# RMS norm sums as columns instead of rows, broadcast by a diagonal product, and a modulation slab reduced earlier

## What was changed

`sum_squares` makes the squares the stationary operand and one column of ones the moving one, so the 256 sums come out as 2 columns of 128 tokens (one per partition) behind a product with `zero` that opens the bank. Variance, root, reciprocal and Newton step work on these 2 columns. VectorE then writes two 128x128 diagonal matrices, and TensorE multiplies them by ones into a new bank "ssNr", from which `scaled` reads the reciprocal roots for all 256 tokens. The two zero products of `keep_running` for norms 2 to 4 stand between the sums and this product; the 4, 4 and 6 that stood ahead of "pq0", "zq0" and "rt0" are gone. The dot products of modulation slab "ada1" are issued ahead of the first norm's VectorE work. The new bank entries shift the later banks of the plan.

```diff
--- before.py
+++ after.py
@@ -189,7 +189,7 @@
 
 def make_plan():
 
-    pl = [("ss1", "D", []), ("cq", "D", []), ("ckr", "D", ["in_small"]), ("lx0", "D", []), ("sscq", "D", [])]
+    pl = [("ss1", "D", []), ("ss1r", "D", []), ("cq", "D", []), ("ckr", "D", ["in_small"]), ("lx0", "D", []), ("sscq", "D", [])]
     pl += [(f"lx{i}", "D", [f"in_lx{i // 2}"] if i % 2 else []) for i in range(1, 4)]
     pl += [(f"qp{t}{i}", "A", []) for t in range(2) for i in range(2)]
     pl += [(f"kv{t}{i}", "D", ["qkv"] if (t, i) == (1, 1) else []) for t in range(2) for i in range(2)]
@@ -199,12 +199,12 @@
     pl += attention_plan("a", first_fill())
     pl += [(f"ya{i}", "D", ["o_attn"] if i == 3 else []) for i in range(4)]
     pl += [(f"xo{i}", "D", [f"w_out{i // 2}"] if i % 2 else []) for i in range(4)]
-    pl += [("ss2", "D", [])]
+    pl += [("ss2", "D", []), ("ss2r", "D", [])]
     pl += [("pq0", "A", []), ("ht0", "A", []), ("ht1", "A", []), ("sc0", "A", []), ("ht2", "A", []), ("ht3", "A", [])]
     for h in range(1, PH):
         pl += [(f"pq{h}", "A", [f"w_query{h // 2}"] if h % 2 else []), (f"sc{h}", "A", ["keys"] if h == PH - 1 else [])]
     pl += [(f"acc{i}", "D", []) for i in range(4)]
-    pl += [("ss3", "D", [])]
+    pl += [("ss3", "D", []), ("ss3r", "D", [])]
     pl += [(f"zq{t}", "A", []) for t in range(2)] 
     pl[-1] = (pl[-1][0], "A", ["in2_0"])
     pl += [("zk0", "D", []), ("zk1", "D", ["in2_1"]), ("zv0", "A", []), ("zv1", "A", ["in2_2"])]
@@ -214,7 +214,7 @@
     pl += [(f"wa{i}", "D", ["w_pa"] if i == 3 else []) for i in range(4)]
     pl += [(f"wb{i}", "D", ["w_pb"] if i == 3 else []) for i in range(4)]
     pl += [(f"xp{i}", "D", [f"w_o_2{i // 2}"] if i % 2 else []) for i in range(4)]
-    pl += [("ss4", "D", [])]
+    pl += [("ss4", "D", []), ("ss4r", "D", [])]
     pl += [("rt0", "D", []), ("rt1", "D", [])] + [(f"hu{i}", "A", []) for i in range(4)]
     pl += [("pos", "D", []), ("cnt", "D", [])]
     return pl
@@ -380,7 +380,7 @@
     dve_step = sem("dve_step")
     act_step = sem("act_step")
     zero_ready = sem("zero_ready")
-    silu_ready, square_ready = sem("silu_ready"), sem("square_ready")
+    silu_ready, square_ready, rstd_diag = sem("silu_ready"), sem("square_ready"), sem("rstd_diagonal_ready")
     var_ready, std_ready = sem("var_ready"), sem("std_ready")
     scaled_ready, h_ready = sem("scaled_ready"), sem("h_ready")
     trig_arg, trig_done = sem("trig_arg"), sem("trig_done")
@@ -654,10 +654,19 @@
         def sum_squares(name, n):
 
             b = begin(name)
+            nc.tensor.matmul(b[:, 0:TT], zero, ones[:, 0:TT], start=True, stop=False)
             for k in range(DC):
                 if k % 2 == 0:
                     pe.wait_ge(square_ready, 4 * n + k // 2 + 1)
-                last = nc.tensor.matmul(b[:, 0:T], ones, sqx[:, k, :], start=(k == 0), stop=(k == DC - 1))
+                for t in range(TT):
+                    last = nc.tensor.matmul(b[:, t:t + 1], sqx[:, k, t * P:(t + 1) * P], ones[:, 0:1], start=False,
+                                            stop=(k == DC - 1 and t == TT - 1))
+            done(last)
+            keep_running(f"{name}r", 2 if n else 0)
+            b = begin(f"{name}r")
+            pe.wait_ge(rstd_diag, n + 1)
+            for t in range(TT):
+                last = nc.tensor.matmul(b[:, t * P:(t + 1) * P], ones, newt[:, t * P:(t + 1) * P], start=True, stop=True)
             done(last)
 
         def attention(tag, hd, nth, fill):
@@ -720,6 +729,7 @@
             wait_emptied(pe, f"{tag}AT1")
 
         pe.wait_ge(consts_in, 32)
+        pe.wait_ge(zero_ready, 1)
         sum_squares("ss1", 0)
         w = slab3(8, A0)(slab("in_small"))
         pe.wait_ge(dots_done, 3)
@@ -812,7 +822,6 @@
                                             keys[:, 2 * h + p, :], start=True, stop=True)
             done(last)
 
-        keep_running("pq0", 4)
         query(0)
         def turn_tokens(i):
 
@@ -865,7 +874,6 @@
                 last = nc.tensor.matmul(b[:, :], hT[:, k, t * P:(t + 1) * P], w[:, k, :], start=(k == 0), stop=(k == DC - 1))
             done(last)
 
-        keep_running("zq0", 4)
         for n, kind in enumerate(("zq", "zk", "zv")):
             for t in range(TT):
                 token_tile(f"{kind}{t}", f"in2_{n}", t, fresh=2 if n == 0 and t == 0 else None)
@@ -894,7 +902,6 @@
 
 
         sum_squares("ss4", 3)
-        keep_running("rt0", 6)
         rt = [begin(f"rt{t}") for t in range(TT)]
         for k in range(DC):
             pe.wait_ge(h_ready, 24 + k + 1)
@@ -1095,7 +1102,7 @@
         A(crow[:, :], crow[:, :], ACT.Silu).then_inc(silu_ready, 1)
         act.wait_ge(x_in, 16)
         A(sqx[:, :, :], xT[:, :, :], ACT.Square).then_inc(square_ready, 4)
-        root(1, T)
+        root(NORMS["n1"], TT)
         modulated(0)
 
         act.wait_ge(trig_arg, 1)
@@ -1137,7 +1144,7 @@
         act.wait_ge(c_in, 32)
         A(crow[:, :], crow[:, :], ACT.Silu).then_inc(silu_ready, 1)
         squares(1)
-        root(NORMS["n2"], T)
+        root(NORMS["n2"], TT)
         modulated(1)
         def query_out(h):
 
@@ -1185,7 +1192,7 @@
 
 
         squares(2)
-        root(NORMS["n3"], T)
+        root(NORMS["n3"], TT)
         modulated(2)
         for t in range(TT):
             freed(A(qk2[:, t, 0:8, :], take(f"zq{t}")[:, :].rearrange("p (h d) -> p h d", h=8), ACT.Copy))
@@ -1204,7 +1211,7 @@
 
         attention_rest("b", HD2, 1, branch_gate)
         squares(3)
-        root(NORMS["n4"], T)
+        root(NORMS["n4"], TT)
         modulated(3)
         for i in range(4):
             freed(A(htok[:, i // 2, (i % 2) * 512:(i % 2 + 1) * 512], take(f"hu{i}")[:, :], ACT.Copy))
@@ -1291,14 +1298,20 @@
         def stream_norm(n, name, norm):
 
             b = take(name)
-            freed(name, V.tensor_scalar(var[:, 0:T], b[:, 0:T], 1.0 / D, EPS, ALU.mult, ALU.add))
+            freed(name, V.tensor_scalar(var[:, 0:TT], b[:, 0:TT], 1.0 / D, EPS, ALU.mult, ALU.add))
             V.nop().then_inc(var_ready, 1)
-            inverse_root(NORMS[norm], T)
+            inverse_root(NORMS[norm], TT)
+            for t in range(TT):
+                ins = V.tensor_scalar(newt[:, t * P:(t + 1) * P], ident, rst[:, t:t + 1], None, ALU.mult)
+            ins.then_inc(rstd_diag, 1)
 
         def scaled(n):
+
+            b = take(f"ss{n + 1}r")
             for c in range(DC):
-                V.scalar_tensor_tensor(out=hT[:, c, :], in0=xT[:, c, :], scalar=amul[:, n, c:c + 1], in1=rst[:, 0:T],
+                V.scalar_tensor_tensor(out=hT[:, c, :], in0=xT[:, c, :], scalar=amul[:, n, c:c + 1], in1=b[:, 0:T],
                                        op0=ALU.mult, op1=ALU.mult).then_inc(scaled_ready, 1)
+            freed(f"ss{n + 1}r", V.nop())
             dve.wait_ge(h_ready, DC * (n + 1))
 
         def amuls(n, gname):
@@ -1418,8 +1431,9 @@
         slab_dots("ada0")
         dve.wait_ge(consts_in, 32)
         dve.wait_ge(x_in, 16)
+        slab_dots("ada1")
         stream_norm(0, "ss1", "n1")
-        for i in range(1, 4):
+        for i in range(2, 4):
             slab_dots(f"ada{i}")
         mod_bias(0, 0)
         amuls(0, "norm1_g")
```

## What the kernel has to compute

```python
def rms_norm(x, g):
    y = x * lax.rsqrt(jnp.mean(x * x, axis=-1, keepdims=True) + EPS)
    return y * g

def block(x, c, ...):                       # twice, with weights of its own
    mod = silu(c) @ w_ada + b_ada           # [1024] @ [1024, 6144]
    shift1, scale1, gate1, shift2, scale2, gate2 = split(mod, 6)
    h = rms_norm(x, norm1_g) * (1 + scale1) + shift1
    ...                                     # attention and a second branch, merged into y
    x = x + gate1 * (y @ w_out)
    h2 = rms_norm(x, norm2_g) * (1 + scale2) + shift2
    x = x + gate2 * experts(h2)             # gathered rows, or routed experts
```

## The kernel as it stood

| | us |
|---|---|
| median of 3 runs | 1674.21 |
| lowest, highest | 1671.01, 1676.36 |
| profiled execution, time | 1670.97 |
| profiled execution, span | 1669.1 |

### One profiled run, no edit

One profiled execution on the slowest core, in us unless ns is written; L12 is line 12 of the kernel. 1 busy time (PEld: TensorE's weight loads), 2 busy tenths in 40 slices (PEclk: granted clock), 3 DMA queues, 4 the chain that ended last, 5 costly groups with the idle time before them and its releaser, 6 DMA issues.

```text
span 1669.1 us, 24508 instructions
## 1 busy us (share of the span) xinstructions
PE 1467.3 (88%) x9562; PEld 1171.9 (70%) x9562; DVE 876.1 (52%) x2227; ACT 470.5 (28%) x1253; POOL 286.2 (17%) x260
## 2 busy tenths in 40 slices
PE   2999999698989888888888899999999888888887
PEld 1888887598878888888778747888755444444444
DVE  6787756877777777777774546522342111111112
ACT  1152212344444444444444312210211111111111
POOL 0000000254444454444445100000000000000000
PEclk8999999899999999999999999999999999999999
DMA  9554786699999999999999986566579999999996
GB/s 388 228 202 152 302 350 242 268 421 421 418 420 411 421 419 421 415 421 421 417 419 417 375 348 256 198 266 238 201 303 400 429 428 429 428 428 428 428 429 268
DMA packets 61288, 595.76 MB, mean 357 GB/s; under 512 B 6928, under 2 KB 7312, under 8 KB 8464
## 3 DMA queue, kind: packets, MB, share of 16 engines
q1 hardware_dynamic: 24336, 326.12, 47.3%
q0 software_dynamic: 36864, 268.45, 38.9%
HBM read 593.50 MB, written 1.05 MB: 356 GB/s over the span
## 4 chain that ended last, share of the span: by engine, by line
PE 52%; DMA 33%; DVE 11%; issue 2%; ACT 1%; POOL 0%; SPq 0%; DVEq 0%; POOLq 0%; ACTq 0%
PE bank L641 20%; DMA weight_slabs<-in_w_moe 18%; PE bank L839 14%; DMA gathered_rows<-in_expert_uv,work 10%; PE bank L962 5%; DMA weight_slabs<-in_expert_uv,work 3%; PE bank L865 2%; PE bank L799 2%; PE bank L939 2%; DVE weight_slabs L1645 1%; DVE gathered_rows L1645 1%; PE bank L660 1%; DVE weight_slabs L1317 1%; DVE work L1592 1%; PE bank L990 1%
## 5 line engine op out<-in xcount | busy, mean ns | idle before, releaser
L839 PE MATMUL bank<-work,weight_slabs 128*128 128x128 f32 x2048 | 272.1, 295 | 71.7 <-ACT work L1182 71.6
L839 PEld LDWEIGHTS bank<-work,weight_slabs 128*128 128x128 f32 x2048 | 264.8, 210 | 83.5 <-ACT work L1182 81.0
L839 PE MATMUL bank<-work,gathered_rows 128*128 128x128 f32 x2048 | 250.2, 278 | 25.0 <-ACT work L1182 24.9
L839 PEld LDWEIGHTS bank<-work,gathered_rows 128*128 128x128 f32 x2048 | 242.6, 193 | 34.5 <-ACT work L1182 31.3
L1645 DVE CUSTOM_DVE_ANT_0 gathered_rows<-gathered_rows,work 128x1024 f32<-128x1024 f32 x128 | 156.7, 1226 | 146.9 <-DMA gathered_rows<-in_expert_uv,work 142.4
L641 PE MATMUL bank<-hT,weight_slabs 128*128 128x256 f32 x992 | 219.9, 382 | 1.2 <-ACT hT L1043 1.2
L1253 POOL DMA_INDIRECT gathered_rows<-in_expert_uv,work x128 | 141.4, 1105 | 442.9 <-DVE work L1632 303.9
L641 PEld LDWEIGHTS bank<-hT,weight_slabs 128*128 128x128 f32 x992 | 188.6, 191 | 30.6 <-issue 2.8
L1253 POOL DMA_INDIRECT weight_slabs<-in_expert_uv,work x128 | 144.6, 1130 | 209.2 <-PE bank L839 204.9
L962 PE MATMUL bank<-weight_slabs,work 128*32 128x512 f32 x992 | 129.6, 669 | 53.3 <-DMA weight_slabs<-in_w_moe 52.5
L1645 DVE CUSTOM_DVE_ANT_0 weight_slabs<-weight_slabs,work 128x1024 f32<-128x1024 f32 x128 | 151.4, 1221 | 36.3 <-DMA weight_slabs<-in_expert_uv,work 34.9
(11 more groups left out here) (314 smaller groups left out, 1548.6 us busy)
## 6 DMA issues: line engine op xcount, KB each, us to landing
weight_slabs<-in_w_moe SPq DMA_DIRECT2D x93, 2048.0 KB, 20.6
weight_slabs<-in_slabs SPq DMA_DIRECT2D x55, 2048.0 KB, 12.1
gathered_rows<-in_w_moe SPq DMA_DIRECT2D x2, 2048.0 KB, 14.7
weight_slabs<-in_slabs SPq DMA_DIRECT2D x2, 1024.0 KB, 10.9
gathered_rows<-in_expert_uv,work POOLq DMA_INDIRECT x128
weight_slabs<-in_expert_uv,work POOLq DMA_INDIRECT x128
weight_slabs<-in_slabs SPq DMA_DIRECT2D x1, 1664.0 KB, 28.2
weight_slabs<-in_slabs SPq DMA_DIRECT2D x1, 1280.0 KB, 19.0
```

The lines of the kernel that those rows point to most:

```text
L839: last = nc.tensor.matmul(ps[c // 2][:, (c % 2) * T + t * P:(c % 2) * T + (t + 1) * P], row_at[k][:, D + c * P:D + (c + 1) * P], diag[:, k ...
```

## Expected

The prediction took a chain of waits through all four norms, with TensorE bounding the projections, so gains add: 2.6 + 2.4 + 1.8 + 2.3 = 9.1 us, less about 0.6 for lost cover, giving 1665.6 us, range 1660 to 1671.5.

## Measured

The edit hardly moved the run time (-0.16%).

| | before | changed |
|---|---|---|
| median of 21 runs, us | 1674.43 | 1671.42 |
| lowest, highest, us | 1670.18, 1676.57 | 1665.4, 1675.97 |
| profiled execution, us | 1670.97 | 1672.09 |

The ratio is 0.9984 with a 95% interval of 0.9976 to 0.9992: 3.0 us, or 0.16%, faster, a third of the 9.1 us of the sum. The two profiled executions stand the other way round (spans 1669.1 and 1670.3 us), so a second trace of each kernel was taken; all are in the table further down. The executions fall into groups: 4 of the 21 of the kernel before and 12 of the 21 of the changed one took less than 1672 us, three of the latter less than 1667 us.

The account below looks back on a forecast made before the run.

Parts of the forecast that it names:

- lost cover: Whole kernel: about 0.6 us taken off the 9.1 us sum of the gains at the four norms.
- The chain runs through each norm: All four stream norms stand between a residual sum and the first matmul reading hT; summed gains 9.1 us.
- The 256-wide steps: Second norm: root and five VectorE steps, reciprocal alone 1.75 us; two-column steps priced at 0.17 us, about 0.2 with link.
- product and hand-over: Second norm, behind the two diagonals: 0.7 us of the 2.5 us counted from the loaded table.
- the last pair of squares: Norm sums: 128-row loads with 32 columns cost 0.115 us an instruction, so this pair needs 0.9 us.
- the way to the other side: Norms' ends: granted clock falls, following stretches start slow, 4 us a norm, giving 1681 us; slower had chance 0.05.
- The removed zero products sit in waits: At the norms: the zero products taken out stand in waits; no size of their own was given.
- its own times (29.38 less 26.6): First norm: short norm ends near 26.6 us, third slab starts there instead of at 29.38; gain put at 2.6.
- TensorE bounds the projections: Between norms: transfers start on releases that move along with TensorE, so the four gains add to 9.1 us.

Follow-up runs that it names:

- the short norm alone: The changed kernel with the dots of slab ada1 put back behind the first norm; ratio to the kernel before 0.9991, median 1672.61 us of 12 runs.

## Looking back

### Why the prediction was wrong in size

**The outcome and its main cause.** The forecast summed gains of 9.1 us at the four norms, took 0.6 us off for lost cover and named 1665.6 us; 3.0 us were measured (ratio 0.9984, interval 0.9976 to 0.9992). So the direction and not the size was right, and the chance of 0.74 for more than 0.3% was too high. The main cause of the missing part is TensorE's clock: in the new sums every 128-row weight load is followed by a product of one column, and the granted clock drops from 1.00 (2.4 GHz) to 0.50 (1.2 GHz) in them or shortly behind them. With 128 columns of ones as the moving operand (256 in the product that opens the bank), and no fewer weight loads, the clock stayed at 1.00 in norms 2 to 4, each of these fell to 6.6 or 7.1 us from the changed kernel's 9.2, 8.1 and 7.7, and the kernel reached a ratio of 0.9952, 5.4 us below the changed one. That is close to the forecast time, though not by its sum: at full clock a norm gains 1.5 us over the kernel before. By the traces, the three norms and the stretch behind the fourth took 37.69 us with 128 columns, and 42.99 and 41.28 us in two executions of the changed kernel, so 3.6 to 5.3 us lie there. Another 3.0 us of the difference of the spans lie ahead of the second norm, where the clock kept up too. Of these the columns are not shown to be the cause: a kernel with one-column sums, different from the changed one only in having no zero products inside norms 2 to 4, began its second norm at 272.48 us, against 271.74 with 128 columns and 274.75 in the changed kernel.

**What bounds the norms (right).** The chain runs through each norm. The 256-wide steps shrank as priced: the reciprocal from 1.75 to 0.17 us, the two diagonals 0.48, from variance to written diagonals 1.95 us, and product and hand-over 0.72 us at full clock where 0.7 was forecast.

**The time of the sums (the first wrong step).** The forecast counted 0.9 us for the last pair of squares and let the root start when its table was loaded, at 277.9 us. But in the second and fourth norm the squares of the first chunks are ready long before TensorE gets to them; all 32 instructions are issued behind the last projection and take 3.7 us at full clock, as long as the 16 row products (3.62 us). So the sums gain nothing. With a full clock the second norm took 6.57 us in place of 8.11, a gain of 1.5 where 2.4 was in the sum.

**The clock (the second and larger wrong step).** It was named as the way to the other side, at 4 us a norm, and left out of the sum. It cost 2.6 us in the second norm: the same instructions took 6.57 us at a clock of 1.00, in a trace of the changed kernel with only the slab's dots put back behind the first norm, and 9.20 us in the changed kernel. There the sums took 4.68 instead of 3.71 us, two zero products 3.76 instead of 1.96, and these held the broadcast back 1.4 us behind the diagonals. So the second norm lost 1.1 us instead of gaining 2.4, the third gained 0.5 to 0.7 instead of 1.8, the fourth 0.4 instead of 2.3. In one trace of the changed kernel the stretch behind the fourth norm was 17.95 us where before it was 15.81, the route products taking 5.87 instead of 3.74 us; in a second pair of traces it was 16.42 against 16.38, so a loss there is not shown to belong to the change. In the kernels with one-column sums the clock was below 1.00 ahead of the scaled chunk in 11 of 12 norms traced (8 of 9 where the zero products in them were kept), with row sums in none of 9, with 128 columns in none of 3. At the start, where TensorE comes from idling, the 32 one-column instructions took 6.96 us in four traces of four, 0.22 us each against 0.12 at full clock; with 128 columns they took 6.10 us. The Trainium skill, in "TensorE: Matmul & The Clock Gate", section "Part 1: The HAM clock gate", says that the clock is throttled by default and that activity releases it. It also says there that the point of the change differs from run to run with the phase. The one norm of 12 that kept its clock would fit such a shift; no run here shows that this is the reason.

**The zero products (wrong as put).** "The removed zero products sit in waits" holds for the waits, but the number left matters for the clock. Without the two that remain inside each norm the ratio was 1.001, against the changed kernel's 0.9984: the second norm's broadcast came earlier, and the first query behind it took 9.70 us instead of 7.14.

**The first norm (right, and lost later).** The scaled chunk came 2.96 us earlier; 2.6 was forecast, though its own times (29.38 less 26.6) give 2.8. It took both parts: with the slab's dots moved alone it came 0.27 us earlier and the ratio was 0.9994, with the short norm alone 0.32 us. But the first projection also waits for its own weight slab, which lands at 33.5 us, and for the three zero products behind it, so it began 1.7 us earlier; the clock, 0.57 from 52 to 56 us where it was 1.00 before, took most of the rest, and the second norm began at 274.75 us against 274.70. That TensorE bounds the projections, so that gains add, missed this transfer and this clock.

**Where the measured 3.0 us come from (open).** In two traces whose times, 1673.89 and 1671.17 us, lie near the medians, the norms and the stretch behind the fourth one together took 41.24 us before and 41.28 after: no gain. The 2.7 us between them lie in the stretch from the third norm to the fourth, 224.10 against 221.39 us, where no instruction differs and the granted clock at 1044 to 1052 us was 0.55 and 0.60 in one and 0.67 and 0.90 in the other. Over all traces that stretch was 221.61, 224.10 and 225.70 us with row sums, and 221.39 to 221.74 us in the four traces with column sums that keep their zero products; without these it was 224.04 us. The times fall into groups as well: 4 of 21 executions before and 12 of 21 of the changed kernel took less than 1672 us. Both would fit a change that makes the longer form of that stretch rarer, but one to three traces of a kernel do not show it.

### What to carry to other kernels

Price a TensorE rewrite by what it does to the granted clock, not only by its instructions: weight loads with one-column products keep the engine busy at 0.12 us each and still lost the clock here in most norms, and widening the moving operand to 128 columns cost no time (3.73 against 3.71 us); the kernel with it was 5.4 us faster. When a sum is taken behind a queue of projections, count all of its instructions, not those behind the last input. And take a second trace of both kernels where the difference is small: two traces of the kernel before differed by 2.9 us of span, as much as the change was worth.

### What the runs showed of the hardware that was not expected

In the second norm of the changed kernel TensorE was busy for all of the 4.00 us from 276 to 280 us, with 24 products, and the granted clock was 0.66 in that stretch; where the sums streamed 128 columns of ones it was 1.00 with the engine equally busy. So the busy time that the profile shows does not tell whether the clock is kept. In the second norm the clock fell at about 277.3 us in both traces of the changed kernel. It did not fall in the second norm of a kernel with an edit at the start alone, whose sums began 0.15 us earlier (274.60 against 274.75 us).
